# A hybrid recurrence and convolution layer on eight cores: its lead, its first-stage jobs and its end rearranged

**Profile.** The page is one execution under the profiler, slowest core; times in us unless marked ns, Lnnn a source line. Parts: engine busy times, 40 slices in busy tenths (PEclk is TensorE's granted clock), DMA queues, the critical chain, the costliest instruction groups (busy, mean ns, idle before and its releaser), DMA issues.

```text
span 992.1 us, 22229 instructions; the slowest of 8 cores (983.5 to 992.1 us)
## 1 busy us (share of the span) xinstructions
PE 925.9 (93%) x6880; PEld 535.2 (54%) x6880; DVE 670.5 (68%) x1188; ACT 552.8 (56%) x918; POOL 401.5 (40%) x550
## 2 busy tenths in 40 slices
PE   6688988799969999999999999999999999699996
PEld 1167766677635455555565555555555555344442
DVE  0066866577755578888888888888887887544433
ACT  0366867534364466666666666666666666313222
POOL 0233423210023345454555546545465464533442
PEclk9999999899989999999999999999999999899999
DMA  8899284362060015034133033033053144624442
GB/s 249 281 180 226 86 225 86 54 91 39 2 196 10 14 21 104 14 53 75 20 68 60 18 65 60 18 70 55 17 72 54 22 77 74 144 85 153 141 144 104
DMA packets 63138, 87.47 MB, mean 88 GB/s; under 512 B 37552, under 2 KB 37552, under 8 KB 62128
## 3 DMA queue, kind: packets, MB, share of 16 engines
q1 hardware_dynamic: 48208, 56.69, 20.2%
q0 software_dynamic: 14816, 29.36, 18.2%
HBM read 98.62 MB, written 8.39 MB: 108 GB/s over the span
## 4 chain that ended last, share of the span: by engine, by line
PE 82%; ACT 6%; DMA 5%; issue 3%; DVE 2%; POOL 1%; ACTq 0%; DVEq 0%; SPq 0%; POOLq 0%
PE pb L652 44%; PE pb L794 11%; PE pb L762 6%; PE pb L309 5%; PE pb L327 4%; DMA s_xt<-x_pre 2%; ACT s_junk L343 2%; PE pb L269 2%; PE pb L682 2%; PE pb L645 1%; PE pb L259 1%; PE pb L671 1%; DMA s_wpa<-w_pa 1%; ACT s_W L380 1%; DMA s_kt<-s_kh 1%
## 5 line engine op out<-in xcount | busy, mean ns | idle before, releaser
L652 PE MATMUL pb<-s_hT_own,s_wc 128*128 128x512 bf16 x1024 | 239.9, 383 | 3.7 <-DVE s_ymixT L1012 1.9
L652 PE MATMUL pb<-s_hT_own,s_wh 128*128 128x512 bf16 x1024 | 235.8, 379 | 0.0
L652 PEld LDWEIGHTS pb<-s_hT_own,s_wc 128*128 128x128 bf16 x1024 | 98.0, 99 | 112.6 <-issue 9.2
L652 PEld LDWEIGHTS pb<-s_hT_own,s_wh 128*128 128x128 bf16 x1024 | 97.6, 98 | 106.8
L1199 POOL TENSOR_SCALAR s_acc<-s_u,s_convw 128x512 f32<-128x512 f32 x32 | 23.5, 736 | 184.9 <-PE pb L706 164.2
L794 PE MATMUL pb<-s_hT_own,s_ymixT 128*128 128x512 bf16 x384 | 89.3, 382 | 1.8 <-POOL s_ymixT L1156 1.1
L1131 POOL TENSOR_SCALAR s_SpF<-s_UF,s_rF 128x128 bf16<-128x128 f32 x120 | 44.9, 375 | 61.0 <-DVE s_UF L941 58.2
L872 ACT ACTIVATE s_EP<-s_BB 128x512 f32<-128x512 f32 x64 | 40.4, 631 | 46.5 <-DVE s_BB L1028 46.5
L309 PE MATMUL pb<-s_hTp,s_wpa 128*128 128x512 bf16 x256 | 61.8, 384 | 4.4 <-ACT s_hTp L355 2.5
L327 PE MATMUL pb<-s_wpa,s_hTp 128*128 128x128 bf16 x1024 | 65.4, 224 | 0.0
L762 PEld LDWEIGHTS pb<-s_wh,s_hT_own 128*128 128x128 bf16 x1024 | 60.1, 98 | 7.9 <-issue 0.6
(11 more groups left out here) (162 smaller groups left out, 1868.2 us busy)
## 6 DMA issues: line engine op xcount, KB each, us to landing
s_wh<-w_hd POOLq DMA_DIRECT2D x8, 1280.0 KB, 10.6
s_xt<-x_pre SPq DMA_DIRECT2D x16, 512.0 KB, 15.8
s_wc<-w_cv POOLq DMA_DIRECT2D x8, 1024.0 KB, 9.1
s_W<-w_ss SPq DMA_DIRECT2D x7, 1024.0 KB, 12.3
s_wc<-x_own SPq DMA_DIRECT2D x11, 512.0 KB, 3.7
out<-s_wc SPq DMA_DIRECT2D x11, 512.0 KB, 2.6
s_W<-x_own SPq DMA_DIRECT2D x10, 512.0 KB, 7.1
s_wpa<-w_pa POOLq DMA_DIRECT2D x8, 512.0 KB, 10.6
```

What stands on the lines that cost most here:

```text
L652: mm = e.matmul(bank[:, :], lhsT=w[:, j, :], rhs=hT_own[:, b, j, :], start=(j == 0), stop=(j == KD - 1))
```

**Timings so far.**

| what | value |
|---|---|
| time, median of 3 executions | 993.18 us |
| profiled execution, its own time | 993.13 us |
| span of the profiled core (the slowest) | 992.1 us |
| spans of the 8 cores | 983.5 to 992.1 us |
| mean granted TensorE clock, 8 cores | 0.980 to 0.985 |
| busy: TensorE, VectorE, ScalarE, GpSimd | 93%, 68%, 56%, 40% of the span |
| chain that ended last: TensorE, ScalarE, DMA | 82%, 6%, 5% |
| forget gates of the jobs, L383 on ScalarE, 66 to 262 us | 44 of 655 ns |
| scaling of a 128x1024 tile on GpSimd, L486, 66 to 262 us | 16 of 1288 ns |

**Reference program.**

```python
shift, scale, gate = jnp.split(jax.nn.silu(c) @ w_ada[l] + b_ada[l], 3, axis=-1)
h = rmsnorm(x, norm_w[l]) * (1.0 + scale[:, None]) + shift[:, None]
hc = rmsnorm(xc, norm_w[l]) * (1.0 + scale_c) + shift_c
p = h @ w_in[l]
pc = hc @ (w_in[l, :, :HG_COLS] if last else w_in[l])
...
f_f = lb_f + (1.0 - lb_f) * jax.nn.sigmoid(zf)      # keys are 1 - f
f_b = lb_b + (1.0 - lb_b) * jax.nn.sigmoid(zb)
...
S_new = exp(b_last) * S + einsum(k * exp(b_last - bcum), v)   # b = cumsum of log f
o = mask(q k decay) v + (q * exp(bcum)) S
...
y_hg = rmsnorm_per_head(o) * silu(p_gate)
y_cv = bg * conv3(cg * h_conv, w) * silu(gate_conv)
y = jnp.concatenate([y_hg, y_cv], axis=-1) @ w_out[l]
x = x + gate[:, None] * y
return rmsnorm(x, final_norm_w)
```

**Modification.** In the lead the first token tiles are loaded between the first weights, the small tables by ScalarE's queue, and the second block's tiles after the last weights; half the rows are copied by ScalarE. The first stage takes all eight heads of a block before the next block; the second block is no longer prepared in the lead, and the transposes are laid out anew. The forget gate goes from ScalarE to GpSimd (`forget`), which scales the tiles one by one between. In the second stage the gate's weights are loaded in two parts behind the transposing transfers. At its end the convolution's last channel takes the blocks in the order of the output, three output sums are opened before the last unit is done, buffers are moved for that, and the last tile is handled in halves.

```diff
-        preps = [("pre", 3), ("pre", 2), ("own", 3), ("own", 2), ("pre", 1), ("own", 1), ("pre", 0), ("ctx", 0), ("own", 0)]
+        preps = [("pre", 3), ("pre", 2), ("own", 3), ("pre", 1), ("own", 2), ("pre", 0), ("own", 1), ("ctx", 0), ("own", 0)]
...
-        xT_at = {1: 0, 2: 5, 3: 9, 4: 13, 5: 16, 6: 20, 7: 23, 8: 25}
-        xT_per = {1: 2, 2: 2, 3: 2, 4: 3, 5: 2, 6: 3, 7: 4, 8: 2}
-        sq_at = {p: [xT_at[p] - 4 + i // 2 for i in range(prep_tiles[p])] for p in range(2, NPREP)}
+        xT_at = {1: 4, 2: 8, 3: 12, 4: 16, 5: 20, 6: 24, 7: 28, 8: 30}
+        xT_per = {1: 2, 2: 2, 3: 2, 4: 2, 5: 2, 6: 2, 7: 4, 8: 4}
+        sq_at = {p: [xT_at[p] - (4 if p == 1 else 5) + i // 2 for i in range(prep_tiles[p])] for p in range(1, NPREP)}
...
-        jobs = [(4 * g + h, 0, hTp[k % 2], 512, k, True) for g in range(2) for k in range(2) for h in range(4)]
-        jobs += [(h, 0, hTp[k % 2], 512, k, True) for k in range(2, NBP) for h in range(NH)]
+        jobs = [(h, 0, hTp[k % 2], 512, k, True) for k in range(NBP) for h in range(NH)]
...
             load_ss(0)
             load_ss(1)
+            load_xt(0)
             load_ss(2)
+            load_xt(1)
             load_ss(3)
-            load_xt(0)
-            load_ss(4)
-            load_xt(1)
-            load_ss(5)
...
             load_xt(2)
-            load_ss(6)
             load_xt(3)
-            load_ss(7)
+            for c in range(4, KD):
+                load_ss(c)
+
+            e.wait_ge(S[f"d_ss{(KD - 1) % 4}"], 16 * (KD // 4))
             for p in range(1, NPREP):
+                if p == 2:
+                    e.wait_ge(S["p_z"], 2)
...
-            for c in range(KD):
+            for c in range(KD - 1):
                 ada(c)
             e.wait_ge(S["g_xs"], 4)
             e.wait_ge(S["g_const"], 3)
             for j in range(4):
                 xT(0, j, first[j])
+            ada(KD - 1)
             rows_to_columns()
...
-                e.wait_ge(S["a_sg"], n + 1)
-                f0 = 1 if d == 1 else 513 - N
-                e.activation(out=fp[n % 2][:, f0:f0 + N], in_=sgp[n % 2][:, 0:N], func=AF.Identity,
-                             scale=noml[:, d, h:h + 1], bias=1.0).then_inc(S["a_f"], 1)
...
+            def forget(n):
+                h, d, hT, N, k, own = jobs[n]
+                f0 = 1 if d == 1 else 513 - N
+                e.wait_ge(S["a_sg"], n + 1)
+                if n >= 2:
+                    e.wait_ge(S["v_E"], n - 1)
+                e.tensor_scalar(out=fp[n % 2][:, f0:f0 + N], in0=sgp[n % 2][:, 0:N], scalar1=noml[:, d, h:h + 1], scalar2=1.0,
+                                op0=ALU.mult, op1=ALU.add).then_inc(S["g_f"], 1)
...
             for n in range(NJP):
                 h, d, hT, N, k, own = jobs[n]
+
+                forget(n + 1)
                 e.wait_ge(S["v_E"], n + 1)
                 e.tensor_tensor(out=carry[:, h:h + 1], in0=Ep[n % 2][:, 0:1], in1=fp[n % 2][:, 1:2], op=ALU.mult).then_inc(S["g_cy"], 1)
...
-                for p in range(2, NPREP):
-                    if rstd_at[p] == n:
-                        scale(p)
+                for p in range(1, NPREP):
+                    for i in range(prep_tiles[p]):
+                        if rstd_at[p] + max(0, i - 1) == n:
+                            scale(p, i)
...
-        MORD = list(range(NH - 1)) + list(range(NH, NM)) + [NH - 1]
+        MORD = list(range(NH - 2)) + list(range(NH, NM)) + [NH - 2, NH - 1]
...
+                if s == U1:
+                    proj("h", m, wv[:, 0], bm)
+                    proj("cg", m, wv[:, 2], bm)
+                    outer_G(n - 1, t)
+                    scores(t, 0)
+                    proj("bg", m, wv[:, 1], bm)
+                    outer_F(n - 1, t)
+                    out_open(0)
+                    scores(t, 1)
+                    heads_out(t)
+                    out_open(1)
+                    sumsq(t)
+                    out_open(2)
+                    for q in range(3):
+                        out_close(q)
+                    continue
...
+            e.activation(out=junk3[:, 0:HALF], in_=yt[k][:, 0:HALF], func=AF.Square, accum_out=fs[:, 0, 0:1]).then_inc(S["a_fsq"], 1)
+            e.wait_ge(S["a_fsq"], p + 1)
+            e.activation(out=fs[:, 1, 0:1], in_=fs[:, 0, 0:1], func=AF.Identity, scale=1.0 / D, bias=EPS).then_inc(S["a_fh"], 1)
+            e.wait_ge(S["v_yx"], 1)
+            e.activation(out=junk3[:, HALF:D], in_=yt[k][:, HALF:D], func=AF.Square, accum_out=fs[:, 0, p:p + 1]).then_inc(S["a_fsq"], 1)
...
-            scaled(NCO - 1)
+
+            p, k = NCO - 1, (NCO - 1) % 3
+            e.wait_ge(S["v_yt"], 2 * p + 2)
+            e.wait_ge(S[f"d_xr{k}"], 16 * (p // 3 + 1))
+            e.tensor_tensor(out=yt[k][:, HALF:D], in0=yt[k][:, HALF:D], in1=xr[k][:, HALF:D], op=ALU.add).then_inc(S["v_yx"], 1)
...
+            for hf in range(NHALF):
+                hs = slice(hf * HALF, (hf + 1) * HALF)
+                e.scalar_tensor_tensor(out=ot[k][:, hs], in0=yt[k][:, hs], scalar=fs[:, 2, p:p + 1], in1=fw_bc[:, hs],
+                                       op0=ALU.mult, op1=ALU.mult).then_inc(S["v_ot"], 1)
...
-            e.dma_start(out=gate_bc[:], in_=badag_d[:, :]).then_inc(S["d_gb"], 16)
-            for j in range(KD):
-                e.dma_start(out=wga[j], in_=wga_d[j, :, :]).then_inc(S["d_ga"], 16)
...
                 keysT_F(s - 1)
+
+                if s <= 2:
+                    for j in range(4 * s - 4, 4 * s):
+                        e.dma_start(out=wga[j], in_=wga_d[j, :, :]).then_inc(S[f"d_ga{s - 1}"], 16)
+                if s == 3:
+                    e.dma_start(out=gate_bc[:], in_=badag_d[:, :]).then_inc(S["d_gb"], 16)
```

More of the change, by code:

```diff
@@ L363, in stageP_act @@
             rstds(0)
-            for i in range(4):
-                squares(1, i)
-            rstds(1)
+            e.wait_ge(S["v_c"], 1)
+            e.activation(out=csg[:, 0, 0:1], in_=cv[:, 0, 0:1], func=AF.Sigmoid)
+            e.wait_ge(S["p_ada"], KD)
+            for g in range(2, 4):
+                e.activation(out=mrow[:, g * 512:(g + 1) * 512], in_=pb[2 + g][0:2, :], func=AF.Copy).then_inc(S["a_row"], 1)
             e.wait_ge(S["v_mod"], 2)
@@ L434, in stageP_dve @@
             e.wait_ge(S["p_ada"], KD)
-            for g in range(4):
+            for g in range(2):
                 e.tensor_copy(out=mrow[:, g * 512:(g + 1) * 512], in_=pb[2 + g][0:2, :]).then_inc(S["v_row"], 1)
@@ L480, in load_pa, with scale @@
                 e.dma_start(out=wpa[:, h].rearrange("p a b c -> p (a b c)"), in_=wpa_d[h, :, :], max_dma_last_dim=4096).then_inc(S[f"d_pa{h}"], 16)
-            def scale(p):
+            def scale(p, i):
+                xi = tile0[p] + i
                 e.wait_ge(S["a_rstd"], p + 1)
[L484 to L487, removed]
+                e.tensor_scalar(out=homes[home[xi]], in0=homes[home[xi]], scalar1=rstd[:, xi:xi + 1], scalar2=0.0,
+                                op0=ALU.mult, op1=ALU.add).then_inc(S["g_xs"], 1)
+            def forget(n):
[6 more added lines that the diff above has]
+                                op0=ALU.mult, op1=ALU.add).then_inc(S["g_f"], 1)
             e.wait_ge(S["p_ada"], KD - 3)
             load_pa(0)
-            scale(0)
+            for i in range(4):
+                scale(0, i)
             e.wait_ge(S["p_ada"], KD - 1)
             load_pa(1)
-            scale(1)
             e.wait_ge(S["p_ada"], KD)
@@ L522, in stageP_pool @@
                     e.dma_start(out=wc[1][:], in_=wcv_d[1, :, :], max_dma_last_dim=4096).then_inc(S["d_wc1"], 16)
+            for n in range(NJP + 1, NJ):
+                forget(n)
         def after_stageP(e):
@@ L581, in blk2, with blkc @@
             return 3 - t % 4 if (t // 4) % 2 else t % 4
+        def blkc(m):
+            return blk2(m) if m // 4 == NCC - 1 else blk1(m)
         def dF(hd):
@@ L599, in build @@
                 kinds = [("gt", m)] * CV + [("g", n)] * P1 + [("z0", n)] * P1 + [("z1", n)] * P1 + [("q", n)] * P1 + \
-                    [("h", m)] * CV + [("v", n)] * P1 + [("cg", m)] * CV + [("bg", m)] * CV + [("one", t)] * (t >= 0)
+                    [("h", m)] * CV + [("v", n)] * P1 + [("cg", m)] * CV + [("bg", m)] * CV + \
+                    [("out", 0), ("out", 1)] * (s == U1) + [("one", t)] * (t >= 0) + [("out", 2)] * (s == U1)
             else:
-                for x in range(8):
+                for x in range(3 if s == NE else 0, 8):
                     kinds.append(("out", 8 * (s - NE) + x))
-                    if x == 4 and t < U1:
+                    if x == (5 if s == NE else 4) and t < U1:
                         kinds.append(("one", t))
@@ L622, in take_bank @@
             return PRJ[r % 5]
-        wog = [wh[0][:, 0:4 * D]] + [hT_own[:, b, :, :].rearrange("p j t -> p (j t)") for b in range(3)]
+        hTb = [hT_own[:, b, :, :].rearrange("p j t -> p (j t)") for b in range(4)]
+        wog = [wh[0][:, 0:4 * D], wc[0][:], hTb[2], hTb[3]]
```

(84 more changed lines are left out.)

46 lines of the change are left out of this document (28 added, 18 removed).

**Outcome.** The kernel now needs 0.53% less time.

The changed kernel takes 987.3 us, median of six executions, beside 992.73 us for the kernel before: a ratio of 0.9947, 95% interval 0.993 to 0.9965. It is half a per cent faster, not the three per cent that were forecast. The profiled execution took 985.85 us, the span of its slowest core is 984.8 us (992.1 before).

What follows compares the result with a forecast made beforehand. The prediction took TensorE as the limit in the steady part, with gains only where it isn't: 9 + 10 + 4 + 5 + 3 = 31 us, 993.2 to 962 us, range 950 to 977.

Steps and rivals of the forecast that it cites:

- Lead: Before the first job: tiles loaded among the first weights and scaled while the last land; first job 9 us earlier.
- Jobs: Job stage: gates off ScalarE and evenly spread transposes give back idle time and clock, less about 3 us wait: 10 us.
- the way to the other side: First eight jobs: each waits 3 us for weights, 24 us, and GpSimd delays scans: 996 us; slower by over 2%: 0.03.
- Where the stages meet: Between the two stages: the transposing transfer no longer shares queues with the gate weights, saving 4 of 5.6 us.
- Before the output: The 18 us stretch before the output: output sums opened there should save 5 us.
- Last tile: At the end: halving the last tile shortens the 2.35 us add and the 1.28 us scaling, saving 3 us.

**Why the prediction was wrong.**

The forecast was 962 us, 31 us of gain in five terms; the kernel took 987.3 us against 992.73 (ratio 0.9947, 0.993 to 0.9965).

**The main cause is the loads of the jobs' weights.** The change runs all eight heads of a block one after another, so a new head's weights, which before were first needed for heads 4 to 7 at the ninth job, are needed at each of the first eight. It left the loads where they were, one for each job, three jobs ahead, in GpSimd's queue, and put the forget gate of the next job in front of them. So the load for job n+3 goes out only when job n+1 has its projection and sigmoid, and the first two of these loads then run beside 4 MB of token tiles issued at that time: they took 10.3 and 14.6 us to land, the last one, without tiles, 6.25 us. TensorE waited 13.1 us for them (1.9 before), a further 3.8 us for a scaled tile, and in the 33 us around these waits its granted clock was 0.75 to 0.76 in the mean, with single groups at 0.50 to 0.52, that is at the lower of its two levels, 1.2 GHz (eight matmuls in 3.44 us, against 1.89 us for a group of eight at full clock). The first eight jobs took 57.9 us instead of 43.3. With the same loads issued in the lead, and nothing else changed, the kernel took 971.59 us, a ratio of 0.9798 (0.9782 to 0.9813) to the kernel before; with no such loads at all 971.57 us. So the loads' late issue cost about 15 us (14.8 by the two ratios, each taken to its own executions of the kernel before, 15.7 by the two times). The change without this loss is worth about 20 us and not 31; the rest of the gap lies in the lead and before the output.

It has two parts. With the load only moved ahead of the gate (and of the carry behind it) the kernel took 980.25 us (ratio 0.9869), with only the gates put back on ScalarE 979.82 us (0.9879): the gate in front is worth some 7 us. The other 7 or 8 us are that a load issued three jobs ahead runs beside the tiles even where the gate is out of its way: in these two kernels a load issued at 60.39 and at 57.53 us took 14.68 and 14.70 us. The Trainium skill, "DMA: Bandwidth & Descriptors", section "Issuing engines are not separate DMA queues", states that transfers started by the scalar, sync and gpsimd engines run on the same 16 DMA engines and interleave. The traces agree in kind: 6.25 us for a head's load by itself, 10.3 to 14.70 us beside tiles that another engine had issued. That it is the time of issue and not the amount of bytes is shown by the loads in the lead, which moved the same bytes without a wait.

Point by point. The lines of the first point are, before, the scaling of the first block's tiles on GpSimd and the end of TensorE's products of the conditioning weights:

```profile
43.94 4.40 POOL L486 TENSOR_SCALAR s_xt<-s_xt,s_rstd 128x1024 f32<-128x1024 f32 x4 [13.42 <-ACT s_rstd L350]
```

```profile
44.65 5.29 PE L269 MATMUL pb<-s_W,s_sc 128*2 128x512 f32 x8 [4.20 <-DMA s_W<-w_ss]
```

and after, the end of the same products:

```profile
42.69 3.60 PE L265 MATMUL pb<-s_W,s_sc 128*2 128x512 f32 x8
```

- **Lead, 9 us forecast, 3.7 us measured: the path was misread.** The forecast read from the chain that the first job waits for its tiles (20.10 us), their squares and a scaling up to 56.29 us. But that load, these squares and this scaling are those of the second block's tiles, and what followed it in the chain was the load of the third job's weights, issued behind it on GpSimd. The first block's four tiles were scaled at 48.3 us, and TensorE's products of the conditioning weights ended later, at 49.9 us; they were the limit already. After the change they end at 46.3 us: eight of 3.6 us or more each, 5.8 us of waits between them for weights, and 1.9 us of transposes. So the first job began 3.7 us sooner, at 52.04 us instead of 55.76; over all eight cores it is 1.8 us in the mean.
- **Jobs, 10 us forecast, 6.4 us lost: the step that failed.** The term set the freed 655 ns a job of ScalarE and the even spread against one new wait of 3 us. That wait was there (3.8 us). What the sum put at nothing was the weights, which the forecast had named only as the way to the other side, at 3 us for each of eight jobs, 24 us; the first eight jobs lengthened by 14.6 us, in three waits for weights, the one for the tile and the low clock behind them, and the rest gained only 8.1. With the loads in the lead, the jobs gain 9.8 us, nearly all of it in the rest (156.0 us from the ninth job on, against 165.6 before), what was forecast. But the reason given for it was half wrong: most of it came from the other edits to this stage (the new order, the even spread of the transposes, the scaling tile by tile; no run separates them), not from the freed ScalarE. With the gates back on ScalarE and all else as changed, the rest of the jobs took 158.1 us, against 157.4 with the gates on GpSimd; with the loads in the lead as well the two are 157.8 and 156.0.
- **Where the stages meet, 4 us forecast, 5.9 us measured in the long stretch that begins there: right.** The 5.6 us wait for transposed keys is gone; TensorE waits 2.3 us for the gate's weights, which now come behind them, and the clock from 285 to 308 us is 1.00 where it was 0.85.
- **Before the output, 5 us forecast, 1.6 us measured: mis-sized.** The 4.1 us wait for masked scores is down to two, of 1.2 and 0.8 us, but the transfer of the last transposed keys, which begins at 843.80 us, took 10.39 us to land and TensorE waited 3.8 us for them; in the 18 us stretch (845 to 863 us now, 850 to 868 before) TensorE is busy 11.79 us, not more than the 12.31 before. What that transfer ran beside was not tried.
- **Last tile, 3 us forecast, 2.4 us measured: right.**

**What to carry to other kernels.**

When an order of work is changed, list for every load by which job it is now first needed, and move its issue with it: a load that was far ahead in one order is late in another, without a line of it being touched. An instruction put into a queue that also issues transfers makes each transfer behind it wait for that instruction's inputs (here the load for the fifth job went out 4.9 us later for the gate and the carry in front of it). And a chain of waits names what ended last, not what the next job needed: before a link of it is priced, look which job it fed, and what else that job waited for.

**What the runs showed of the hardware that was not expected.**

A scaling of a 128x1024 tile on GpSimd is not of one length. In the changed kernel with all weight loads issued in the lead (971.59 us), GpSimd's timeline has:

```profile
66.43 3.62 POOL L484 TENSOR_SCALAR s_xt<-s_xt,s_rstd 128x1024 f32<-128x1024 f32 x2
...
70.85 2.13 POOL L484 TENSOR_SCALAR s_xt<-s_xt,s_rstd 128x1024 f32<-128x1024 f32 x1
...
74.20 1.11 POOL L484 TENSOR_SCALAR s_xt<-s_xt,s_rstd 128x1024 f32<-128x1024 f32 x1
```

The one at 74.20 us, with VectorE idle, takes 1.11 us; those at 66.43 (1.81 us each) and 70.85 us (2.13 us) run while VectorE scans (1.27 us from 66.41, 1.24 us from 70.82) and multiplies keys (1.27 us from 67.79, where the same multiply took 0.75 us at 62.44), both with two tensors read from SBUF. The Trainium skill's "GPSIMD Engine Reference", section "8. Key points", states that GpSimd shares its SBUF interfaces with VectorE and contends with VectorE instructions that have two SBUF inputs; these rows agree, at up to 1.0 us for one scaling. It is part of the 4.9 us wait that this kernel keeps.
